# Keys of the scores by transposes, edge fix-ups on GpSimd, and new step placements in a fused hybrid layer

### What is the reference?

```python
h = rmsnorm(x, g_pre_mix) * (1 + scale1) + shift1
z = h @ w_in                                   # 1024 -> 512 q | 128 k | 128 v | 512 lx | 512 lg
attn = attention(rope_2d(q), rope_2d(k), v, cached k and v, sink)   # window of 128, plus context
xc = centred_conv(lx, conv_w, conv_b)          # 4 taps along time
r, ig = sigmoid(xc @ w_r + b_r), sigmoid(xc @ w_i + b_i)   # blocks of 64 channels, per direction
log_a = 8 * r * log_sigmoid(lam);  a = exp(log_a)
u = sqrt(1 - exp(2 * log_a)) * (ig * xc)
h_t = a_t * h_{t-1} + u_t                      # scanned forward and backward
lru = (hs_f + hs_b) * gelu(lg)
x = x + gate1 * rmsnorm(concat[attn, lru] @ w_out, g_post_mix)
f = square(relu(h2 @ w_up)) @ w_down           # h2 from x, as h; width 4096
x = x + gate2 * rmsnorm(f, g_post_mlp)
```

### Which lines change?

The keys for the scores are no longer a matrix product of their own: the keys staged in `KVS`, tokens on partitions and with their bias, are transposed (f32, 128x128) into the same PSUM bank. In TensorE's order they come after the `kv` tiles and the bias row of the queries; VectorE's rotation of them moves behind the convolutions of chunks 0 and 1. The edge operations of the convolution's input and of the decays move from VectorE to GpSimd. Steps of the recurrence, of the modulation products, of four query tiles, of weight loads and of the first output tile are placed anew.

```diff
-RP_AT = {0: 6, 2: 7, 4: 8, 7: 9}
+RP_AT = {1: 6, 4: 7, 6: 8, 7: 9}
-BASE = {1: 6, 2: 32, 3: 46}
-LRU_AT = {'lx0': -23, 'lx1': -23, 'edges': -23, 'conv0': -22, 'tap0': -15, 'tap1': -13, 'tap2': -11, 'xcb': -22, 'gate0': 2, 'gate1': 2, 'a0': 3, 'a1': 6, 'gate2': 3, 'a2': 4, 'gate3': 6, 'sqrt': 9, 'ux': 10, 'u': 11, 'scan0': 16, 'scan1': 17, 'sum': 9}
+BASE = {1: 4, 2: 32, 3: 46}
+LRU_AT = {'lx0': -23, 'lx1': -21, 'edges': -21, 'conv0': -23, 'tap0': -15, 'tap1': -13, 'tap2': -13, 'xcb': -14, 'gate0': 2, 'gate1': 2, 'a0': 4, 'a1': 5, 'gate2': 3, 'a2': 4, 'gate3': 6, 'sqrt': 10, 'ux': 10, 'u': 12, 'scan0': 16, 'scan1': 17, 'sum': 15, 'edge2': 9}
-MOD_AT = {5: 4, 12: 5, 15: 6, 23: 7, 41: 8, 43: 9, 53: 10, 66: 11}
+MOD_AT = {4: 4, 11: 5, 14: 6, 19: 7, 43: 8, 46: 9, 55: 10, 67: 11}
-PRE = [("lx", n) for n in range(4)] + [("rp", j) for j in range(2)] + [("kv", t) for t in range(8)] + [("gate", n) for n in range(8)] + ...
+PRE = [("lx", n) for n in range(4)] + [("kv", t) for t in range(8)] + [("rp", j) for j in range(2)] + [("gate", n) for n in range(8)] + ...
@@ pe_rp
+            if jj == 0:
+                pe.wait_ge(kv_cp, 4 * th + 4)
+                for t in range(4):
+                    ins = pe.transpose(out=out[:, t * 128:(t + 1) * 128], in_=KVS[4 * th + t][:, 0:128], identity=identf[:])
+                ins.then_inc(rp_mm, 1)
+                return
@@ tensor_program
-            for j in range(2):
-                pe_rp(pe, j)
+            pe.wait_ge(bias_ok, 2)
             for t in range(NTT):
...
             pe_bias_row(pe, wq, 7, 512)
+            for j in range(2):
+                pe_rp(pe, j)
...
-                if t == 77:
+                if t == 79:
...
                     pe_out(pe, 0)
@@ scalar_program
-                if t == 78:
+                if t == 80:
                     act_sq(act, 0)
@@ vector_program
-            dve_edges(dve, 0)
-            dve_rope(dve, 0)
             for n in range(3):
                 dve_conv(dve, 0, n)
-            dve_rope(dve, 1)
-            dve_edges(dve, 1)
             for n in range(3):
                 dve_conv(dve, 1, n)
...
+            dve_rope(dve, 0)
+            dve_rope(dve, 1)
             dve_rope(dve, 2)
             dve_rope(dve, 3)
...
-                if t == 84:
+                if t == 83:
...
                     dve_x1(dve, 0)
@@ GpSimd
+        def pool_edges(pool, c):
+            lxb = LXB[c % 2]
+            pool.wait_ge(lx_cp, 2 * c + 2)
+            pool.memset(lxb[:, 0:1, 0:2], 0.0)
+            pool.memset(lxb[:, 3:4, 258:259], 0.0)
+            pool.tensor_scalar(out=lxb[:, 1:4, 0:2], in0=lxb[:, 0:3, 256:258], scalar1=fl, scalar2=0.0, op0=ALU.mult, op1=ALU.add)
+            pool.tensor_scalar(out=lxb[:, 0:3, 258:259], in0=lxb[:, 1:4, 2:3], scalar1=fl, scalar2=0.0, op0=ALU.mult, op1=ALU.add).then_inc(lx_edge, 1)
+        def pool_edge2(pool, c):
+            a3 = [T2[dd].rearrange("p (s n) -> p s n", s=4) for dd in range(2)]
+            for dd in range(2):
+                pool.wait_ge(a2_ok, 2 * c + dd + 1)
+                out = a3[0][:, 1:4, 0:1] if dd == 0 else a3[1][:, 0:3, 255:256]
+                pool.tensor_scalar(out=out, in0=out, scalar1=fl, scalar2=0.0, op0=ALU.mult, op1=ALU.add).then_inc(lx_edge2, 1)
...
+            pool_edges(pool, 0)
             pool_conv0(pool, 0)
+            pool_edges(pool, 1)
             pool_conv0(pool, 1)
...
+            pool_edge2(pool, 0)
             pool_sum(pool, 0)
...
-                if t == 9:
+                if t == 10:
                     pool.wait_ge(rp_out, 10)
                     pool_modw(pool, 7)
...
-                if t == 16:
+                if t == 11:
                     pool.wait_ge(gemv_ok, 4)
                     pool_modw(pool, 9)
...
-                if t == 34:
+                if t == 40:
                     pool_modw(pool, 11)
-                if t == 39:
+                if t == 42:
                     pool_wup(pool, 0)
-                if t == 59:
+                if t == 64:
                     pool_wup(pool, 1)
```

More of the change, by code:

```diff
@@ L78 @@
         STEPS[BASE[_c] + _off].append((_what, _c))
-MOD_AT = {5: 4, 12: 5, 15: 6, 23: 7, 41: 8, 43: 9, 53: 10, 66: 11}
+MOD_AT = {4: 4, 11: 5, 14: 6, 19: 7, 43: 8, 46: 9, 55: 10, 67: 11}
 MOD_DVE = {t + 1: n for t, n in MOD_AT.items()}
-PRE = [("lx", n) for n in range(4)] + [("rp", j) for j in range(2)] + [("kv", t) for t in range(8)] + [("gate", n) for n in range(8)] + [("rp", j) for j in range(2, 6)] + [("lg", m) for m in range(8)]
+PRE = [("lx", n) for n in range(4)] + [("kv", t) for t in range(8)] + [("rp", j) for j in range(2)] + [("gate", n) for n in range(8)] + [("rp", j) for j in range(2, 6)] + [("lg", m) for m in range(8)]
 GEN = []
@@ L351, in pe_rp @@
             out = bank(BANK[("rp", j)])
-            wt, col, row = (wkv, 0, 0) if jj == 0 else (wq, (jj - 1) * 128, 256 + (jj - 1) * 128)
             pe_before(pe, ("rp", j))
+            if jj == 0:
[4 more added lines that the diff above has]
+                return
+            wt, col, row = wq, (jj - 1) * 128, 256 + (jj - 1) * 128
             for k in range(8):
                 pe.matmul(out, lhsT=wt[:, k, col:col + 128], rhs=hT[:, k, th * 512:(th + 1) * 512], start=k == 0, stop=False)
-            pe.wait_ge(bias_ok, 2 if jj == 0 else 3)
+            pe.wait_ge(bias_ok, 3)
             pe.matmul(out, lhsT=ROWB[:, row:row + 128], rhs=ONES, start=False, stop=True).then_inc(rp_mm, 1)
@@ L803, in dve_rope @@
             dve.tensor_tensor(out=RPC[m], in0=bank(b), in1=ropeC[:, th * 512:(th + 1) * 512], op=ALU.mult).then_inc(rp_rd, 1)
[L805 to L811, removed]
         def dve_conv(dve, c, n):
@@ L835, in dve_lru @@
                     dve.scalar_tensor_tensor(out=T3[dd], in0=T3[dd], scalar=1.0, in1=T1[dd], op0=ALU.add, op1=ALU.mult).then_inc(u_ok, 1)
-                a3 = [T2[dd].rearrange("p (s n) -> p s n", s=4) for dd in range(2)]
-                dve.tensor_scalar(out=a3[0][:, 1:4, 0:1], in0=a3[0][:, 1:4, 0:1], scalar1=fl, scalar2=None, op0=ALU.mult).then_inc(lx_edge2, 1)
-                dve.tensor_scalar(out=a3[1][:, 0:3, 255:256], in0=a3[1][:, 0:3, 255:256], scalar1=fl, scalar2=None, op0=ALU.mult).then_inc(lx_edge2, 1)
             if r in (7, 8):
@@ L951, in vector_program @@
                 for what, c in STEPS[t]:
-                    if what == "edges":
-                        dve_edges(dve, c)
                     if what in ("tap0", "tap1", "tap2"):
@@ L1075, in gpsimd_program @@
                 for what, c in STEPS[t]:
+                    if what == "edges":
+                        pool_edges(pool, c)
                     if what == "conv0":
                         pool_conv0(pool, c)
+                    if what == "edge2":
+                        pool_edge2(pool, c)
                     if what == "xcb":
```

### What did one profiled run look like?

How to read it: one execution, slowest core, us unless ns; L and a number is a source line. 1 busy time by engine, 2 the same in 40 slices (tenths; PEclk the granted TensorE clock), 3 DMA queues, 4 the chain that set the end, 5 groups by cost and what they waited for, 6 DMA issues and landing times.

```text
span 488.9 us, 7030 instructions; the slowest of 8 cores (485.2 to 488.9 us)
## 1 busy us (share of the span) xinstructions
PE 406.6 (83%) x2413; PEld 201.2 (41%) x2413; DVE 223.8 (46%) x319; ACT 211.0 (43%) x396; POOL 82.6 (17%) x76
## 2 busy tenths in 40 slices
PE   0249388988768587678889999999998999999995
PEld 0246254433234243334444544444443444444442
DVE  0233176985286678936975433334441201222222
ACT  4643127754775989825864433333330110011111
POOL 0700052949114404040110001100000000000000
PEclk9978789999878857979999999999998999999999
DMA  7999999850579996039999902999902022222121
GB/s 205 239 173 176 200 164 179 212 88 1 86 117 166 264 168 107 0 66 193 283 183 192 202 5 42 146 170 165 167 1 87 1 86 87 86 87 82 49 85 43
DMA packets 14098, 61.77 MB, mean 126 GB/s; under 512 B 2384, under 2 KB 4976, under 8 KB 9456
## 3 DMA queue, kind: packets, MB, share of 16 engines
q0 software_dynamic: 5728, 35.88, 45.3%
q1 hardware_dynamic: 8336, 25.45, 16.5%
HBM read 87.75 MB, written 9.45 MB: 199 GB/s over the span
## 4 chain that ended last, share of the span: by engine, by line
PE 66%; DMA 11%; DVE 9%; issue 6%; ACT 5%; POOL 2%; DVEq 0%; SPq 0%; ACTq 0%; POOLq 0%
PE ps L574 23%; PE ps L559 23%; DMA XA<-w_kv_p 9%; PE ps L332 5%; PE ps L423 5%; PE ps L355 4%; DMA STG<-x_p 2%; DVE XB L821 1%; PE ps L435 1%; DVE XB L852 1%; DVE XB L850 1%; PE ps L386 1%; ACT STG L608 1%; ACT RF L585 1%; DVE STG L831 1%
## 5 line engine op out<-in xcount | busy, mean ns | idle before, releaser
L574 PE MATMUL ps<-XB,XA 128*128 128x512 bf16 x512 | 112.4, 383 | 2.0 <-DVE XA L971 2.0
L574 PEld LDWEIGHTS ps<-XB,XA 128*128 128x128 bf16 x512 | 50.4, 99 | 64.0 <-issue 4.7
L971 DVE TENSOR_TENSOR XA<-STG 128x512 bf16<-128x512 f32 x64 | 44.2, 692 | 64.5 <-ACT STG L730 64.5
L730 ACT ACTIVATE STG<-ps 128x512 f32<-128x512 f32 x64 | 38.0, 597 | 69.6 <-PE ps L559 68.8
L559 PE MATMUL ps<-RC,RD 128*128 128x512 bf16 x256 | 55.6, 379 | 0.0
L981 DVE SCALAR_TENSOR_TENSOR STG<-ps,stat,RF 128x1024 f32<-128x1024 f32 x7 | 9.0, 1284 | 85.3 <-ACT stat L754 85.3
L750 ACT ACTIVATE STG<-ps 128x1024 bf16<-128x1024 f32 x7 | 7.2, 1023 | 89.8 <-PE ps L574 89.8
L559 PEld LDWEIGHTS ps<-RC,RD 128*128 128x128 bf16 x256 | 25.0, 98 | 30.2
L423 PE MATMUL ps<-XA,RD 128*128 128x512 bf16 x128 | 30.8, 400 | 1.3 <-DVE RD L778 0.7
L332 PE MATMUL ps<-RC,XA 128*128 128x512 bf16 x128 | 31.5, 409 | 0.1
L559 PE MATMUL ps<-RC,XA 128*128 128x512 bf16 x128 | 28.1, 379 | 1.7 <-DVE RC L878 1.7
(11 more groups left out here) (207 smaller groups left out, 609.8 us busy)
## 6 DMA issues: line engine op xcount, KB each, us to landing
XB<-w_down_p POOLq DMA_DIRECT2D x8, 1024.0 KB, 22.7
XA<-mod_w_p POOLq DMA_DIRECT2D x5, 1024.0 KB, 13.4
XB<-mod_w_p POOLq DMA_DIRECT2D x4, 1024.0 KB, 13.4
RD<-w_up_p POOLq DMA_DIRECT2D x4, 1024.0 KB, 18.6
STG<-x_scratch SPq DMA_DIRECT2D x8, 512.0 KB, 4.0
y<-STG SPq DMA_DIRECT2D x7, 512.0 KB, 2.6
RD<-mod_w_p POOLq DMA_DIRECT2D x3, 1024.0 KB, 30.4
STG<-x_p SPq DMA_DIRECT2D x1, 2048.0 KB, 10.9
```

Of the source, the lines that this page charges most:

```text
L574: ins = pe.matmul(PS[t % 4][:, hf * 512:(hf + 1) * 512], lhsT=actT[:, c, t * 128:(t + 1) * 128], rhs=wdn[:, c, hf * 512:(hf + 1) * 512], s ...
L730: act.activation(out=RL[n % 4], in_=bank(n % 4 if n < 12 else n % 8), func=AF.Relu).then_inc(f_relu, 1)
L971: dve.tensor_tensor(out=actT[:, c, th * 512:th * 512 + 512], in0=rl, in1=rl, op=ALU.mult).then_inc(f_act, 1)
```

### What were the times without the change?

| what | value |
|---|---|
| time, median of 3 runs | 490.61 us (490.25 to 491.43) |
| the profiled execution: its time, and the span of its slowest core | 490.43 us, 488.9 us |
| spans of the eight cores | 485.2 to 488.9 us |
| busy: TensorE, VectorE, ScalarE, GpSimd | 83%, 46%, 43%, 17% of the span |
| TensorE busy from 58.0 to 105.0 us (preliminary stage) | 41.83 of 47.00 us, granted clock 0.93 |
| from 105.0 to 213.3 us (steps until the output projection begins) | 78.88 of 108.30 us, granted clock 0.82; ScalarE 81.71, VectorE 75.99 us |
| from 213.3 to 254.8 us | 35.75 of 41.50 us, granted clock 0.94 |
| from 254.8 to 371.0 us (first half of the MLP) | 114.15 of 116.20 us, granted clock 1.00 |

### Did it help?

The edit saved 1.2% of the run time.

| what | before | changed |
|---|---|---|
| time, median of 6 runs each, measured side by side | 490.78 us | 484.88 us (484.58 to 486.28) |
| ratio, 95% interval | | 0.9879 [0.9859, 0.9899] |
| profiled execution: its time, and the span of its slowest core | 490.43, 488.9 us | 484.96, 483.4 us |
| key and value bias row to first score, median of 8 cores | 46.06 us | 42.30 us |
| first score to first MLP product, median (range) of 8 cores | 148.66 us (147.3 to 150.4) | 146.54 us (144.1 to 147.6) |

The kernel is 5.9 us faster, 1.2%. The three last lines are differences between starts of groups of matmuls in the timelines of the eight cores, in one profiled execution of each kernel. They place the gain: 3.8 us before the first score, 2.1 us in the steps and the output projection, next to nothing in the MLP.

What follows compares the result with a forecast made beforehand. TensorE was taken to bound the preliminary stage, and ScalarE, VectorE and a throttled TensorE to share the limit in the steps. Sum: 490.6 - 4.1 + 0.1, about 486.6 us, between 483.5 and 489.8 us.

Steps and rivals of the forecast that it cites:

- The preliminary stage is bound by TensorE, and ends 4.1 us earlier: Preliminary stage: TensorE sets the pace from 60 to 104.5 us and reaches the end of `lg` near 100.4 us.
- Its terms: Preliminary stage: about 6.4 us gone (key products, bank wait), less roughly 0.6 us bias wait, about 1.7 us transposes added.
- Eight transposes: Preliminary stage, TensorE: eight added f32 transposes of 128x128 at 0.21 us each, about 1.7 us.
- The wait of the first `kv` tile for the bias row: Preliminary stage: the first `kv` tile now waits for the bias row itself, roughly 0.6 us.
- Six rotations in a row on GpSimd would be just in time, at 99.5 us: Ahead of the scores: six rotations at 3.8 us each from near 76 us end near 99.5 us, little to spare.
- The head start is handed on nearly whole: Steps after the first score: scans keep their step numbers, so the 4.1 us gained earlier is passed on nearly whole.
- The feared way: GpSimd holds the scores back to about 104 us and later placements stretch the steps by some 3 us: 493 us.
- GpSimd's last product of chunk 3: Recurrence: the chain through chunk 3 ends in this product, at 213.1 us before the change, and releases the output projection.
- Nothing sure gained or lost: Steps: the other placements bring no sure gain or loss.
- a throttled TensorE: Steps: ScalarE, VectorE and TensorE at reduced clock share the limit; no size given.
- the first output tile two steps later: Steps: placing the first output tile two steps later may cost a few tenths of a us.

### Why was the prediction right, and where its sum was not?

The main cause of the 5.9 us: TensorE was the limit ahead of the first score, and the key part of the change (the keys for the scores transposed from the staged ones, and later in the order) took 3.8 us off it, of which 3.1 us by eight transposes in place of two matrix products. The other 2.1 us were not forecast. In the kernel before, TensorE's clock falls to half at 120 to 122 us on seven of eight cores and costs 1.7 us on the 16 matmuls there; in the changed kernel it does not. That a fall at this place costs such an amount is shown by a run; that its absence is what earns the 2.1 us of the changed kernel is inferred from the traces, since the changed kernel also does its steps in another order.

**The preliminary stage is bound by TensorE, and ends 4.1 us earlier.** Right: 3.8 us in the median core, 4.2 on core 0. With the key products put back at their new place in the changed kernel, the stage was 3.07 us longer; with only the order changed in the kernel before and the products kept, it was 0.8 us shorter.

**Its terms.** Two of them were off and cancelled, and by that much the agreement of 4.1 us with the measured 4.2 is luck. Eight transposes were put at 0.21 us each, 1.7 us in all, and took 0.88. That price was a mean over a group that ran mostly at half clock: in the start times of that group the transposes followed each other at 0.213 us until 26.7 us and at 0.11 us right after, where the trace's first record of the clock begins. The profile gives a granted clock of 1.00 also for the time ahead of that record, where the spacing says half. Against this, about 1.0 us was overlooked: the TensorE clock is at half until about 64 us, and this slow start, which the first key product had absorbed (3.16 us where a later one took 1.89), now falls on the first two `kv` tiles (1.86 us where a later one takes 1.04). The Trainium skill, TensorE: Matmul & The Clock Gate, section "Part 1: The HAM clock gate", says that "the default state is throttled, and activity releases the throttle"; the trace agrees, with the spacing halving after 5 us of transposes. The wait of the first `kv` tile for the bias row was put at 0.6 us and was 0.68.

**Six rotations in a row on GpSimd would be just in time, at 99.5 us.** Right in kind, too careful in size: they ended at 96.7 us on core 0, and the first score, at 101.9, waited for ScalarE as before.

**The head start is handed on nearly whole.** Right for the path: with the key part alone, edges and steps as before, the kernel took 487.23 us, ratio 0.9918, by which it is 4.0 us faster. Not all of that is the head start: the steps ran shorter too, as told below, while the slowest core lost part of it again. The feared way, GpSimd holding back the scores, did not occur. GpSimd's last product of chunk 3, which was to release the output projection, ended at 207.0 us on core 0, and the projection started at 207.2.

**"Nothing sure gained or lost" in the steps.** This is the term that failed, and it made the forecast 1.7 us too high (486.6 against 484.88, within the range). From first score to MLP the median core took 2.1 us less. The new steps are not needed for such a gain: with the old steps and only the key part changed, the stretch shrank by 1.95 us, and with the new steps and edges but the old keys by 2.3 us. What these kernels share is that TensorE's clock no longer falls at 120 to 123 us. With the old steps the place of the gain can be read: 16 matmuls in a row start 16.1 us after the first score as before and take 1.6 to 1.7 us less. There, in the kernel before, TensorE idled 1.01 and 0.71 us between gates, was busy only 1.64 of 3.40 us, and then ran 3.4 us at half clock on seven of eight cores, while it had 16 matmuls in a row to do: 5.3 us in place of the 3.61 that core 2 took, whose clock stayed up. The test that takes only this away is the kernel before with 13 useless matmuls in those two gaps. Its clock stayed full there, the 16 matmuls took 3.61 us on all cores, and it took 487.24 us, ratio 0.9941 [0.9919, 0.9964], which by the ratio is 2.9 us faster than without them. From first score to MLP it needed 3.1 us less in the median core: 1.7 on these matmuls, the rest with a next fall that is shorter too (3.4 us on seven cores, where it was 10.2 on five). The prediction had spoken of "a throttled TensorE" in the steps but given it no price.

Two things limit this account. The idle gaps alone do not bring the fall: core 2 of the kernel before had the same two gaps and kept its clock, and so did all cores with the key part alone. And a clock kept up at 122 us is not enough: in the kernel before with only the order of the keys changed it stayed up there on all cores, but fell at 129.4 to 130.9 us on four, and these four needed 148.6 to 148.7 us from first score to MLP, as before, where the others needed 146.4 to 146.9. What sets the moment of a fall is not shown. The mean granted clock does not show any of this: it is 0.93 in both kernels, and the median core spends 44.4 us at half clock from the first score to 230 us in both.

**What the placements are good for.** In the median core nothing beyond the key part: its span was 481.5 us with the key part alone and 481.4 with all. But the slowest core sets the time, and there the placements (with the edges) are worth 2.3 us: 485.7 us with the key part alone, 483.4 with all. These are medians of six executions each, and the two sets overlap a little (483.1 to 486.5 and 483.0 to 484.7 us). With the key part alone one core in the profiled execution was at half clock for 13.7 us in a row and needed 4 us more than most others from first score to MLP. By what means the placements narrow this spread is not shown: in the changed kernel three cores had such a stretch of 13.7 us too and needed 147.1 to 147.6 us. What the first output tile two steps later costs, put at a few tenths, was not measured by itself. Nor is it settled which placement keeps the clock up near 122 us, or what the edges on GpSimd are worth: with them back on VectorE the kernel took 485.38 us, and the intervals of the two ratios, [0.9874, 0.9911] and [0.9859, 0.9899], overlap.

### What carries over to other kernels?

Where TensorE is the limit, look for products whose result already lies somewhere in another layout: eight f32 transposes of 0.11 us replaced 3.9 us of matmuls. Before pricing a matmul or transpose from a group's mean, look at the start times of single ones, since a group may have run at half clock. In a stage where TensorE often waits, look at the granted clock of each dense burst that follows a gap, on every core; if it falls there, a few spare matmuls in the gap can be worth more than they cost, as they were here by 2.9 us. The slowest core decides what is gained.

### What was not expected of the hardware?

- Useless work made the kernel faster: 13 matmuls of 248 columns, 1.7 us of TensorE's time, took 2.9 us off.
- Idle gaps of 1.01 and 0.71 us, with TensorE busy 1.64 of 3.40 us around them, were followed by 3.4 us at half clock on seven of eight cores. In a kernel that differs only ahead of the first score, and reaches it 0.8 us sooner after the bias row, the same gaps were followed by none on any core at that place, and on four cores by one at 129.4 to 130.9 us instead. So the same burst behind the same gaps ran at 2.4 GHz (3.61 us) or at 1.2 GHz for most of it (5.3 us).
- f32 transposes alone, 5 us of them, brought the clock from half to full: their spacing went from 0.213 to 0.11 us.
- Eight cores that run the same steps differ in them by 3.0 us in the kernel before (147.35 to 150.4 us), by 4.7 with the key part alone (145.9 to 150.7) and by 5.8 with the filled gaps (144.9 to 150.7). Their clocks fall at other moments and for other lengths; whether that is the whole difference was not tested.
